# Recursion in 64x64 blocks on opposite corners of the array, and 64-column products in two parts by output rows

### What does this kernel compute?

```python
def ssd_chunked(x, a, b, c):
    ...
    y_diag = jnp.einsum('bgcls,bcsghp->bclghp', cb[:, :, None] * L, x)
    ...
def retention_mix(p, positions):
    ...
    scores = jnp.einsum('bclhd,bcshd->bchls', q, k) * decay_in
    y_in = jnp.einsum('bchls,bcshe->bclhe', scores, v)
    zeta = jnp.exp((Q - 1 - idx)[None, :] * log_gamma[:, None])
    kv = jnp.einsum('bcshd,hs,bcshe->bchde', k, zeta, v)
...
for layer in range(DEPTH):
    h = rms_norm(x, norm1_w[layer])
    ...
    x = x + merged @ w_out[layer]
    h2 = rms_norm(x, norm2_w[layer])
    j = layer // 2
    if layer % 2 == 0:
        x = x + swiglu(h2, ffn_wg[j], ffn_wu[j], ffn_wd[j])
    else:
        x = x + moe_swiglu(h2, moe_router[j], moe_wg[j], moe_wu[j], moe_wd[j])
```

### Which lines change?

The diagonal 64x64 blocks of a head's matrix lie in partitions 0 to 63 and 64 to 127, side by side in 64 columns. Levels 0 to 4 work on these two blocks alone, one on the rows and columns 0 to 63 of the array and one on 64 to 127, in turn. X and XT stand together in one buffer (XX); each level forms the updates of both by products, so no transposes of X are taken, and one VectorE operation adds both. VectorE makes the masked blocks in place of GpSimd. Products with 64 output columns per head are issued in two parts, output rows 0 to 63 and 64 to 127. The retention scores, the A products and the two low-rank products alternate between lower and upper partitions.

```diff
-CONSTS = [("ident", 128), ("neghalf", 1), ("ucent", 256), ("mask4", 512), ("merge", 128 * 7), ("rest", 128),
+CONSTS = [("ident", 128), ("neghalf", 1), ("ucent", 256), ("mask4", 512), ("merge", 64 * 6), ("ident64", 64), ("rest", 128),
...
-    for b in (1, 2, 4, 8, 16, 32, 64):
-        merge.append((s // (2 * b) == t // (2 * b)) & (s % (2 * b) < b) & (t % (2 * b) >= b))
+    own_t = 64 * (s // 64) + np.arange(64)[None, :]
+    for b in (1, 2, 4, 8, 16, 32):
+        merge.append((s // (2 * b) == own_t // (2 * b)) & (s % (2 * b) < b) & (own_t % (2 * b) >= b))
     c["merge"] = np.concatenate(merge, 1)
+    c["ident64"] = (s == own_t)
...
-        w_LT = area(32, 1024).rearrange("p (h n) -> p h n", h=8)
-        w_X = area(36, 1024).rearrange("p (h n) -> p h n", h=8)
-        w_XT = area(40, 1024).rearrange("p (h n) -> p h n", h=8)
-        w_P1 = area(44, 1024).rearrange("p (h n) -> p h n", h=8)
+        w_XT = area(32, 1024).rearrange("p (h n) -> p h n", h=8)
+
+
+        w_XX = area(36, 1024).rearrange("p (g x h n) -> p g x h n", g=2, x=2, h=4)
+        w_L = [area(kb, 512).rearrange("p (h n) -> p h n", h=8) for kb in (40, 42, 46, 54)]
+        w_P1 = area(44, 512).rearrange("p (h n) -> p h n", h=8)
+        w_LT = area(52, 512).rearrange("p (h n) -> p h n", h=8)
...
+            def by_halves(b, at, lhs, rhs, start, stop, **more):
+
+                for p0 in (0, 64):
+                    m = mm(b[p0:p0 + 64, at:at + DH], lhs[:, p0:p0 + 64], rhs, start=start, stop=stop, **more)
+                return m
...
-                        m = mm(b[:, h * DH:(h + 1) * DH], s_G[:, tt, h, :], s_xdt[:, tt, h * DH:(h + 1) * DH],
-                               start=True, stop=True)
+                        m = by_halves(b, h * DH, s_G[:, tt, h, :], s_xdt[:, tt, h * DH:(h + 1) * DH], True, True)
...
-                    for q in range(2):
-
-                        b = open_bank(pe, "A", ("sc", l, tt, q), "scT", l, 2 * tt + q + 1)
-                        for i in range(4):
-                            m = mm(b[:, i * P:(i + 1) * P], r_qk[64 * q:64 * q + 64, 4 + i, tt * P:(tt + 1) * P],
+
+                    bs = [open_bank(pe, "A", ("sc", l, tt, q), "scT", l, 2 * tt + q + 1) for q in range(2)]
+                    for i in range(4):
+                        for q in range(2):
+                            m = mm(bs[q][:, i * P:(i + 1) * P], r_qk[64 * q:64 * q + 64, 4 + i, tt * P:(tt + 1) * P],
                                    r_qk[64 * q:64 * q + 64, i, tt * P:(tt + 1) * P], start=True, stop=True)
-                        full(m, ("sc", l, tt, q))
+                            if i == 3:
...
-                    m = mm(b[:, c * P:(c + 1) * P], r_kz[:, c * P:(c + 1) * P], r_v[:, 0, c * P:(c + 1) * P],
-                           start=True, stop=True)
+                    for p0 in (0, 64):
+                        s = slice(c * P + p0, c * P + p0 + DH)
+                        m = mm(b[p0:p0 + 64, s], r_kz[:, s], r_v[:, 0, s], start=True, stop=True)
...
+                lws = [open_bank(pe, "A", ("lw", l, tt), "lwz", l, tt + 1) for tt in range(TT)]
+                avs = [open_bank(pe, "A", ("a", l, j), "a_sig", l, 2 * j + 2) for j in range(2)]
+                for tt in range(TT):
                     for i in range(2):
-                        c = 2 * j + i
-                        m = mm(b[:, i * T:(i + 1) * T], wa_up[64:128, c * P:(c + 1) * P], w_xm[64:128, 12, :],
+                        ws = slice(i * T, (i + 1) * T)
+                        c = 2 * tt + i
+                        m = mm(lws[tt][:, ws], w_xm[0:64, 12, tt * P:(tt + 1) * P], wa_up[0:64, ws],
                                start=True, stop=True)
-                    full(m, ("a", l, j))
+                        if i:
+                            full(m, ("lw", l, tt))
+                        m = mm(avs[tt][:, ws], wa_up[64:128, c * P:(c + 1) * P], w_xm[64:128, 12, :],
+                               start=True, stop=True)
+                    full(m, ("a", l, tt))
...
+            def blocks(b, at, lhs, rhs):
+
+                for i in range(4):
+                    for p0 in (0, 64):
+                        ps = slice(p0, p0 + 64)
+                        m = mm(b[ps, at + i * 64:at + (i + 1) * 64], lhs(i, ps), rhs(i, ps), start=True, stop=True)
+                return m
+
             def core(l, tt):
 
-                for h in range(HEADS):
-                    c, p0 = h // 2, 64 * (h % 2)
-                    b = open_bank(pe, "A", ("A", l, tt, h), "AT", l, 8 * tt + h + 1)
-                    rhs = w_ar[p0:p0 + 64, c, tt, :, :]
-                    mm(b[:, 0:256], w_b[p0:p0 + 64, c, tt * P:(tt + 1) * P], rhs, start=True, stop=True)
-                    full(mm(b[:, 256:512], w_k[p0:p0 + 64, c, tt * P:(tt + 1) * P], rhs, start=True, stop=True),
-                         ("A", l, tt, h))
-                    if l and tt == 0 and h == 1:
+                for c in range(CT):
+
+                    heads = [(2 * c + i, 64 * i) for i in range(2)]
+                    bs = [open_bank(pe, "A", ("A", l, tt, h), "AT", l, 8 * tt + h + 1) for h, _ in heads]
+                    for j, src in enumerate((w_b, w_k)):
+                        for b, (h, p0) in zip(bs, heads):
+                            m = mm(b[:, j * T:(j + 1) * T], src[p0:p0 + 64, c, tt * P:(tt + 1) * P],
+                                   w_ar[p0:p0 + 64, c, tt, :, :], start=True, stop=True)
+                            if j:
+                                full(m, ("A", l, tt, h))
+                    if l and tt == 0 and c == 0:
                         v_up_of(l)
                         gate_rows(l, 0, 1, (2, 3))
-                    if tt == 0 and h == 3:
+                    if tt == 0 and c == 1:
 
                         rows(l)
                 if tt:
@@ -934,56 +959,45 @@
                 for g in range(2):
                     need(pe, "XTi", l, 2 * tt + g + 1)
                     b = open_bank(pe, "A", ("X0", l, tt, g), "Xi", l, 2 * tt + g + 1)
-                    for i in range(4):
-                        m = tr(b[:, i * P:(i + 1) * P], w_XT[:, 4 * g + i, :], ident)
-                    full(m, ("X0", l, tt, g))
+                    full(blocks(b, 0, lambda i, ps: w_XX[ps, g, 1, i, :], lambda i, ps: cst("ident64")[ps, :]),
+                         ("X0", l, tt, g))
                 if tt:
                     gate_rows(l, 1, 1, (1, 2, 3))
-                for v in range(LEVELS):
+                for v in range(LEVELS - 1):
                     for g in range(2):
 
-                        if v == 0:
-                            need(pe, "LT0", l, 2 * tt + g + 1)
-                        elif v < LEVELS - 1:
-                            need(pe, "LTm", l, 8 * tt + 2 * (v - 1) + g + 1)
+                        need(pe, "LTm", l, 6 * tt + (g + 1 if v == 0 else v + 2))
                         if v == 0:
                             need(pe, "Xi", l, 2 * tt + g + 1)
                         else:
-                            need(pe, "Xu", l, 10 * tt + 2 * (v - 1) + g + 1)
+                            need(pe, "Xu", l, 14 * tt + 2 * (v - 1) + g + 1)
                         b = open_bank(pe, "A", ("P1", l, tt, v, g), "P1", l, 12 * tt + 2 * v + g + 1)
-                        for i in range(4):
-                            if v < LEVELS - 1:
-                                m = mm(b[:, i * P:(i + 1) * P], w_LT[:, 4 * g + i, :], w_X[:, 4 * g + i, :],
-                                       start=True, stop=True)
-                            else:
-
-                                m = mm(b[0:64, i * 64:(i + 1) * 64], w_AT[0:64, 4 * g + i, 0, 64:P],
-                                       w_X[0:64, 4 * g + i, 0:64], start=True, stop=True)
-                        full(m, ("P1", l, tt, v, g))
-                        if v:
-
-                            b = open_bank(pe, "A", ("XTC", l, tt, v - 1, g), "XTc", l, 10 * tt + 2 * (v - 1) + g + 1)
-                            for i in range(4):
-                                m = tr(b[:, i * P:(i + 1) * P], w_X[:, 4 * g + i, :], ident)
-                            full(m, ("XTC", l, tt, v - 1, g))
+                        full(blocks(b, 0, lambda i, ps: w_L[v % 4][ps, 4 * g + i, :], lambda i, ps: w_XX[ps, g, 0, i, :]),
+                             ("P1", l, tt, v, g))
                     for g in range(2):
 
                         need(pe, "P1", l, 12 * tt + 2 * v + g + 1)
-                        if v > 0:
-                            need(pe, "XTc", l, 10 * tt + 2 * (v - 1) + g + 1)
-                        if v < LEVELS - 1:
-                            name, sig, k = ("XU", l, tt, v, g), "Xu", 10 * tt + 2 * v + g + 1
-                        else:
-                            name, sig, k = ("XTU", l, tt, g), "XTu", 2 * tt + g + 1
-                        b = open_bank(pe, "A", name, sig, l, k)
-                        for i in range(4):
-                            if v < LEVELS - 1:
```

(105 more changed lines are left out.)

### What does the profiler show before the change?

The page is one execution under the profiler, slowest core; times in us unless marked ns, Lnnn a source line. Parts: engine busy times, 40 slices in busy tenths (PEclk is TensorE's granted clock), DMA queues, the critical chain, the costliest instruction groups (busy, mean ns, idle before and its releaser), DMA issues.

```text
span 2080.6 us, 29590 instructions
## 1 busy us (share of the span) xinstructions
PE 1982.6 (95%) x10924; PEld 1705.2 (82%) x10924; DVE 1596.8 (77%) x1878; ACT 1256.3 (60%) x1488; POOL 80.3 (4%) x90
## 2 busy tenths in 40 slices
PE   7998999899989998999789999999999999999996
PEld 7997988699979886888678888788878878788785
DVE  6768456565548776466489999999989999899996
ACT  5445245344446453254268787787877777777784
POOL 0010220000000011110000000000000000000000
PEclk9999999999989999999789999999999999999999
DMA  7342016445343432117269999998999989899992
GB/s 274 118 162 88 35 41 244 161 163 202 124 169 122 142 122 81 41 41 274 81 238 368 325 377 347 330 380 322 371 341 340 380 321 372 310 374 351 341 384 104
DMA packets 212834, 486.90 MB, mean 234 GB/s; under 512 B 10528, under 2 KB 14752, under 8 KB 212544
## 3 DMA queue, kind: packets, MB, share of 16 engines
q1 hardware_dynamic: 207936, 481.37, 63.9%
q10 hardware_dynamic: 4736, 3.40, 0.6%
HBM read 483.69 MB, written 1.05 MB: 233 GB/s over the span
## 4 chain that ended last, share of the span: by engine, by line
PE 81%; DVE 8%; issue 5%; ACT 4%; POOL 1%; DMA 0%; DVEq 0%; ACTq 0%; POOLq 0%
PE bank L1281 9%; PE bank L1283 9%; PE bank L1282 8%; PE bank L1274 4%; PE bank L1276 4%; PE bank L1275 4%; PE bank L611 2%; PE bank L613 2%; PE bank L612 2%; PE bank L1163 2%; PE bank L1165 2%; PE bank L1166 2%; DVE split L2404 2%; PE bank L598 2%; PE bank L600 2%
## 5 line engine op out<-in xcount | busy, mean ns | idle before, releaser
L2404 DVE TENSOR_TENSOR split<-slab,split 128x1024 fp32r<-128x1024 f32 x672 | 799.1, 1219 | 48.1 <-ACT split L1769 28.2
L1769 ACT CAST split<-slab 128x1024 fp32r<-128x1024 f32 x672 | 697.0, 1050 | 153.9 <-PE bank L1283 94.5
L1281 PE MATMUL bank<-split 128*128 128x512 f32 x896 | 356.7, 398 | 12.8 <-DVE split L2404 12.8
L1283 PE MATMUL bank<-split 128*128 128x512 f32 x896 | 350.9, 392 | 0.0
L1282 PE MATMUL bank<-split 128*128 128x512 f32 x896 | 349.8, 390 | 0.0
L2119 DVE TENSOR_TENSOR split<-slab,split 128x1024 fp32r<-128x1024 f32 x122 | 148.4, 1224 | 130.6 <-ACT split L1650 129.8
L1650 ACT CAST split<-slab 128x1024 fp32r<-128x1024 f32 x122 | 126.9, 1048 | 165.7 <-PE bank L1166 61.1
L1281 PEld LDWEIGHTS bank<-split 128*128 128x128 f32 x896 | 168.8, 188 | 51.1 <-DVE split L2404 17.3
L1283 PEld LDWEIGHTS bank<-split 128*128 128x128 f32 x896 | 168.6, 188 | 36.6
L1459 ACT CAST slab_r<-slab 128x1024 fp32r<-128x1024 f32 x116 | 121.0, 1051 | 126.5 <-PE bank L600 86.2
L1282 PEld LDWEIGHTS bank<-split 128*128 128x128 f32 x896 | 168.9, 189 | 33.2
(11 more groups left out here) (361 smaller groups left out, 3386.4 us busy)
## 6 DMA issues: line engine op xcount, KB each, us to landing
slab<-in_moe_wg SPq DMA_DIRECT2D x112, 1024.0 KB, 7.2
slab<-in_moe_wu SPq DMA_DIRECT2D x112, 1024.0 KB, 7.4
slab<-in_moe_wd SPq DMA_DIRECT2D x112, 1024.0 KB, 7.1
slab<-in_w_in SPq DMA_DIRECT2D x32, 2048.0 KB, 7.9
slab<-in_w_branch SPq DMA_DIRECT2D x6, 2048.0 KB, 8.0
slab<-in_ffn_wg SPq DMA_DIRECT2D x5, 2048.0 KB, 7.7
slab<-in_ffn_wu SPq DMA_DIRECT2D x5, 2048.0 KB, 7.7
slab<-in_ffn_wd SPq DMA_DIRECT2D x5, 2048.0 KB, 7.8
```

The costliest lines, as they stand in the source:

```text
L1281: mm(out[:, :], e_xh[:, par, kt, :], hi[:, ws], start=kt == 0, stop=False)
L1283: m = mm(out[:, :], e_xh[:, par, kt, :], lo[:, ws], start=False, stop=kt == KT - 1)
L1769: up(copy(ring(i)[0], e_raw[h % RAW][:, (i % 2) * QUARTER:(i % 2 + 1) * QUARTER]), "m_hi")
L2404: up(TTo(lo, e_raw[h % RAW][:, (i % 2) * QUARTER:(i % 2 + 1) * QUARTER], plain(hi), ALU.subtract), "m_lo")
```

### How fast was the old version?

| what | value |
|---|---|
| time, median of 3 runs (lowest to highest) | 2085.4 us (2084.32 to 2086.68) |
| profiled execution: its own time, its span | 2082.46 us, 2080.6 us |
| TensorE matmul busy | 1982.6 us, 95% |
| VectorE busy | 1596.8 us, 77% |
| ScalarE busy | 1256.3 us, 60% |
| GpSimd busy | 80.3 us, 4% |
| chain that ended last, by engine | PE 81%, DVE 8%, issue 5%, ACT 4%, POOL 1% |
| mean granted TensorE clock | 0.978 |

### Faster or slower?

New time over old: 0.9779, so faster.

The changed kernel takes 2039.97 us (median of 4 runs, 2038.39 to 2042.95), where the kernel before took 2084.86 us in the runs beside it (2082.55 to 2086.68). The ratio is 0.9779, 95% interval 0.976 to 0.9797. The profiled execution has a span of 2036.6 us. The prediction had the direction right but only 23 us of the 45; the time lies just outside its range of 2040 to 2086.

What follows compares the result with a forecast made beforehand. TensorE's own sequence was taken as the limit (busy 95% of the span, 81% of the chain), with savings shortening the end one for one. Terms sum to about -28 us, less some 4 for VectorE: 2062 us, range 2040 to 2086.

Steps and rivals of the forecast that it cites:

- the pace per instruction: Recursion on 64x64 corners in turn: 42 to 45 ns per instruction, estimated from 75 ns alone and 38 ns at full overlap.
- 16 levels: Sixteen levels of the recursion: each falls from 4.61 to 4.3 us, saving 5 us.
- the four first levels: First levels of the recursion, which had no transposes to drop: they give about 2 us back.
- the last level's transposes: End of the recursion: the transposes there go, 4 x 1.2, saving 5 us.
- 2 for GpSimd: Mask product in the recursion: it leaves GpSimd, with a wait or two on it, saving 2 us.
- 4 for VectorE: Mask products taken over by VectorE between slab splits: a cost of some 4 us.
- 24 groups of 64-column products: Eight-head products, 64 columns each: 1.81 us for 16 instructions becomes 1.4 us for 32, saving 9 us.
- the A products: Strict alternation of partition halves brings 149 ns per instruction to about 110, 4 x 1.2, saving 5 us.
- the scores and the low-rank products: Retention scores and low-rank products, alternating between partition halves: together they save 4 us more.
- The other side: Corners hardly overlap: 60 ns or more per instruction, a level 5.8 us, about 2110 us in all; slower given 0.21.

### Why the gain was forecast in the right direction and at half its size

**The main cause.** The kernel became 45 us faster (2085 to 2040 us) for one reason above all: two products that sit on different halves of TensorE's array run at the same time if they are issued in turn. In the changed kernel 64x64 instructions on opposite corners start 31 ns apart. The same instructions with the corners of a group of four heads one after the other start 38 ns apart and the kernel takes 2049.0 us; in runs of 16 to 32 on a corner they start 51 ns apart, a level takes 5.13 us in place of 3.37, and the kernel takes 2108.5 us, more than the 2085 us before the change, though some 40 us of that (an estimate) come with a lower granted clock. For 64-column products the pace is 30 ns in turn and 54 ns in sequence (2050.4 us). So the smaller shape is no gain by itself: without the turn 96 small instructions (5.13 us) lose against the 40 large ones that they replace (4.61 us), and 32 halves take as long as 16 whole ones. The overlap can be seen where two lines of the changed kernel meet, the last level's two products on opposite corners (L990 on the rows 0 to 63 of the array, L998 on 64 to 127; timeline of PE):

```profile
220.37 0.50 PE L990 MATMUL bank<-arena 64*64 64x64 f32 x5 [0.52 <-DVE arena L2176]
220.66 0.27 PE L998 MATMUL bank<-arena 64*64 64x64 f32 x1
220.71 0.22 PE L990 MATMUL bank<-arena 64*64 64x64 f32 x1
220.76 0.22 PE L998 MATMUL bank<-arena 64*64 64x64 f32 x1
220.77 0.22 PE L990 MATMUL bank<-arena 64*64 64x64 f32 x1
220.82 0.22 PE L998 MATMUL bank<-arena 64*64 64x64 f32 x1
220.82 0.22 PE L990 MATMUL bank<-arena 64*64 64x64 f32 x1
220.88 0.45 PE L998 MATMUL bank<-arena 64*64 64x64 f32 x5
```

Each corner keeps its own pace of about 58 ns, and the other's instructions start beside its own, within 10 ns. This is what the Trainium skill says in "TensorEngine Tiling (Array Packing)", section Key Properties, that different tiles can load weights and multiply in parallel; the traces agree.

**The step that failed: the pace per instruction.** The prediction took 42 to 45 ns for instructions in turn, half of a single corner's pace of 75 ns and a margin on top; 30 to 31 ns were measured. Both parts were too slow. The 75 ns came from 8 instructions whose successor, of another shape, started 0.60 us after the first. That distance holds the start-up of the group and the change of shape: by the trace's records of the single instructions the second start comes 107 ns after the first, six more follow 58 ns apart, and the next shape starts 149 ns behind the last. Within such a group steady starts are 57 to 58 ns apart, as the changed kernel's last level shows (five instructions in 0.45 us, the last 0.22 us long: 0.23 / 4):

```profile
219.40 0.45 PE L990 MATMUL bank<-arena 64*64 64x64 f32 x5
```

Half of 57 is 28.5 ns, and 31 were reached. A level takes 3.37 us and not 4.3, where it took 4.61 before. With that the forecast's own terms for the recursion come close to what was measured: 16 levels x 1.24 = 20 us, 2 for the four first levels (3.85 us before), 5 for the last level's transposes and 2 for GpSimd, less 4 for VectorE, are 25 us, and 25 were measured, where the forecast had 10 before VectorE's 4. (The last level's share came out at 4 x 0.8 us and not 5.) Each of the 24 groups of 64-column products went from 1.81 to 1.09 us where halves stand alone; 24 x 0.72 = 17 us against the 9 that were forecast. About 20 were measured, S and kv among them, which the sum had left out. Some 3 of the 20 are the clock and not the change: in one layer the kernel before ran y and S of the first 128 tokens at a granted clock of 0.50, in the other at 1.00, and the two stages gained 7.1 and 4.0 us.

The other errors partly cancelled these: 9 us were forecast for the A products, the scores and the low-rank products, and together they gave about nothing.

**The transposes and GpSimd's masks.** That the transposes of X go was right, and the row of PE shows no wait for GpSimd any more. But the wait of 2.47 us for it, in the second 128 tokens of the kernel before,

```profile
274.30 1.20 PE L956 MATMUL bank<-arena 128*128 128x128 f32 x8 [2.47 <-POOL arena L2487]
```

has only changed its owner. In the same place TensorE now waits for VectorE (timeline of the changed kernel, PE and DVE; the profile puts the first wait, 2.19 us, down to "issue", but the additions L2173 that this level needs run from 253.21 us):

```profile
253.21 1.28 DVE L2173 TENSOR_TENSOR arena<-arena,bank 128x512 f32<-128x512 f32 x2
254.31 4.69 PE L933 MATMUL bank<-arena 64*64 64x64 f32 x96 [2.19 <-issue]
254.52 0.69 DVE L2200 TENSOR_TENSOR arena<-arena,small 128x512 f32<-128x512 f32 x1
...
258.15 0.69 DVE L2206 TENSOR_TENSOR yT<-arena 128x512 f32<-128x512 f32 x1
258.76 0.68 DVE L2164 TENSOR_TENSOR arena<-arena,const 128x512 f32<-128x512 f32 x1
259.36 1.28 DVE L2173 TENSOR_TENSOR arena<-arena,bank 128x512 f32<-128x512 f32 x2
...
260.14 3.81 PE L933 MATMUL bank<-arena 64*64 64x64 f32 x112 [1.15 <-DVE arena L2164]
```

L2200 to L2206 belong to the group norm of the first 128 tokens, L2164 is the next level's mask and L2173 the additions that the next level needs. They stand in one queue, so two levels take 4.7 and 5.8 us there and not 3.4. In layer 0 the recursion of the second 128 tokens takes 23.8 us against 19.3 for the first; before the change it was 30.6 against 26.2, so the trade of GpSimd for VectorE came out even there (6.8 us gained, as in the first 128 tokens). In layer 1 the waits for VectorE are longer, 1.87 and 2.92 us, and only 4.6 us were gained. A net loss of some 2 us is what the forecast had (4 us for VectorE, less 2 for GpSimd). No run here moved the norm or the masks, so how much each of them costs is not shown.

**The A products: no gain where 5 us were forecast.** Strict turns were to bring 149 ns down to 110. The eight heads of a stage took 4.88 us after the change and 4.76 before. VectorE sets that time: it masks each bank of 512 columns out of PSUM, four in 2.50 us, eight in 5.0, and TensorE waits for the banks:

```profile
821.00 2.50 DVE L2135 TENSOR_TENSOR arena<-bank,const 128x512 f32<-128x512 f32 x4
822.43 2.34 PE L944 MATMUL bank<-arena 64*128 64x256 f32 x16 [0.23 <-DVE arena L2135]
```

Between the waits the pace that was forecast is there: the single starts of a pair of heads are 108 ns apart on average, and between one pair and the next there is a break of 0.45 to 0.6 us. In the kernel before they were 108 ns apart as well, so the 149 ns held waits and not the lack of strict turns. The forecast looked at TensorE's pace alone and not at who empties the banks. The scores gave 0.8 us a layer; the low-rank products lost 0.7 us a layer, as their first product now waits 1.8 us for ScalarE.

**What halves did not gain.** In w and y of the second 128 tokens whole 128x128 products with the state stand between the halves, and these stages won 0.8 us a layer. With the state products in halves as well, a pair of heads in y fell from 1.04 to 0.74 us (the first) or 0.68 us (the second), and the kernel from 2040.0 to 2034.0 us (4.7 us between the spans). The change of shape costs 0.15 to 0.18 us each time. The Trainium skill has the rule in "TensorEngine Tiling (Array Packing)", section Key Properties: changing the tiling mode drains the engine; the trace agrees: between halves a whole state product takes 0.42 us up to the next start, in halves 0.22 us.

**The other side.** The prediction's way to a slower kernel was a level of 5.8 us and 2110 us in all, for corners that hardly overlap. It did not come about, since the corners do overlap. With long stays on a corner a level took 5.13 us, less than that; that this kernel's 2108.5 us lie close to the 2110 is luck, as some 40 us of them are the lower clock, which the prediction did not have in its price.

### What carries over to other kernels?

Cut a product into array tiles only if instructions on different tiles (opposite corners or the two column halves) can be issued strictly in turn; the order of issue decides whether the cut pays. Take a pace from the starts inside a long run of one shape, never from a short group up to the first instruction of another shape, and keep small products of another shape out of such a run. Before counting on a faster TensorE, look at who empties its banks: where VectorE needs 0.62 us for each bank, an order of matmuls changes nothing.

### What was not expected of the hardware?

- Runs of 8 instructions on one corner still overlap with the next run on the other (38 ns apart), runs of 16 to 32 hardly do (51 to 54 ns). The rows of L990 and L998 above show how far it reaches: three instructions of the next run start before the last one of the run before. In the runs of 8 the single starts have the same pattern, three overlapped at each change of corner and the others 58 ns apart. That gives 5 x 58 = 290 ns for 8 instructions, 36 ns each, close to the 38 measured.
- The granted clock moves with such orders of issue. With long runs on a corner it had a mean of 0.70 from 250 to 300 us, with TensorE busy for 47 of these 50 us, and 0.955 over the span; with whole 64-column products 0.966 to 0.974; in the changed kernel 0.976 to 0.979. In the kernel before it spread from 0.972 to 0.978 over its runs, so a small difference says nothing. What sets it is not shown by these runs, but it was worth up to 11 us of 26 in one comparison and more than half of 68 in another, so an experiment's time has to be read together with its clock.
